# Forget logits of a two-layer attention block as a product group of their own, and one rotary key for both row halves

### What is the reference?

```python
def first_block(x, ...):
    for l in range(DEPTH):                                   # 2
        h = _rms_norm(x, norm_g[l])
        proj = jnp.einsum('bsd,dn->bsn', h, w_in[l])
        (a_q, a_k, a_v, a_f, a_gate, b_cq, b_ckv, b_krope, b_gate,
         c_q, c_k, c_v, c_gate) = jnp.split(proj, IN_OFFSETS, axis=-1)
        logf = jax.nn.log_sigmoid((a_f + b_forget[l]).astype(jnp.float32))   # a_f: 6 columns
        cum_logf = jnp.cumsum(logf, axis=1)
        a_out = _fox_attention(a_q, a_k, a_v, cum_logf)      # scores less the key's cum_logf
        ...
        k_rope = _rope(b_krope[:, :, None, :], pos)[:, :, 0, :]   # 64 columns, shared by 6 heads
        b_out = _mla_attention(q_nope, q_rope, k_nope, k_rope, b_v)
        ...
        x = x + jnp.einsum('bsm,md->bsd', mixed, w_out[l])
```

### Which lines change?

The 6 forget columns of `w_in` move from the stream to the parameters (`w_f`, 16 tiles of 6 columns). VectorE splits them to head and tail once per layer (`prepare`), and TensorE multiplies them in a group of 48 products with 6-column weights behind token piece 6; the logits are then scaled, biased and summed behind pieces 6 and 8 instead of behind `kr`. The `kr` piece, now the 64 key columns twice, moves behind the A heads. The rotation gives the key in both row halves with one product, like the query tiles, and a B score takes only the 64 rows that belong to its head. `ncum` has 6 rows instead of 128. `x_rows` of layer 0 moves from token piece 7 to 5.

```diff
 for _name, _n in (("norm_g", 16), ("qn_g", 4), ("kvn_g", 2), ("b_forget", 1),
-                  ("subln_g", 1), ("lam_init", 1), ("one_minus", 1)):
+                  ("subln_g", 1), ("lam_init", 1), ("one_minus", 1), ("w_f", 96)):
...
-        out[n] = 0.0
-        out[n].reshape(P, KT, P)[:, :, 0:B_ROPE + 6] = wi[:, :, np.concatenate([r(bkr, B_ROPE), r(af, 6)])]
-        n += 1
...
-        for c in feats:
+        krope = np.concatenate([r(bkr, 64), r(bkr, 64)])
+        for c in feats + [krope]:
...
+        put("w_f", l, w_in[l][:, 2304:2310].reshape(KT, P, 6).transpose(1, 0, 2).reshape(P, KT * 6))
...
-STEP_RANK = {"score": 1, "gated": 2, "gate": 3, "ada_turn": 5, "ada": 8, "soft": 9, "mixed": 10}
+STEP_RANK = {"score": 1, "gated": 2, "gate": 3, "ada": 8, "soft": 9, "mixed": 10}
...
-    return repeated_column(ident[:, B_ROPE + h:B_ROPE + h + 1])
+    return repeated_column(ident[0:6, h:h + 1])
...
-    pieces += [("feat", "kr", 0)]
     for h in range(6):
         pieces += [("feat", "aq", h), ("feat", "ak", h), ("feat", "ag", h)]
-    pieces += [("low", 0), ("low", 1), ("low", 2), ("lowv", 0)]
+    pieces += [("feat", "kr", 0), ("low", 0), ("low", 1), ("low", 2), ("lowv", 0)]
...
-        if piece == ("feat", "kr", 0):
-            out += [(i, ("forget",)), (i + 1, ("cumsum",))]
+        if i == 6:
+            out.append((i, ("forget",)))
+        if i == 8:
+            out.append((i, ("cumsum",)))
...
-    return steps
+    return [("prepare",)] + steps
...
-              ("tok", 1, 3): [("x_rows",)],
+              ("tok", 1, 1): [("x_rows",)],
...
-    ncum = sb("ncum", [P, T])
+    ncum = sb("ncum", [6, T])
...
-        return nope_k[B_ROPE:B_ROPE + 6, n, :]
+        return nope_k[0:6, n, :]
...
-        pool.memset(ncum[:, :], 0.0).then_inc(sem["zeroed"], 1)
-        pool.memset(late_key[:, :], 0.0).then_inc(sem["zeroed"], 1)
...
+                elif kind == "forget":
+                    pe.wait_ge(sem["forget_weights"], at("forget_weights", 0, l))
+                    ps = bank_for(pe, s, l)
+                    for k in range(KT):
+                        ins = three(ps[0:6, 0:T], wf_head[:, 6 * k:6 * k + 6], wf_tail[:, 6 * k:6 * k + 6],
+                                    h_head[:, k, :], h_tail[:, k, :], k == 0, k == KT - 1)
+                    ins.then_inc(full_sem(s, l), 1)
                 elif kind == "rope":
...
-                    if j == 3:
-
-                        for matrix, cols in ((swap, slice(0, T)), (ident, slice(T, 2 * T))):
-                            for out in (slice(0, B_ROPE), slice(B_ROPE, P)):
-                                ins = pe.matmul(ps[out, cols], matrix[:, 0:B_ROPE], rope[:, 3, :], start=True,
-                                                stop=True, skip_group_check=True)
-                        ins.then_inc(full_sem(s, l), 1)
-                    else:
-                        pe.matmul(ps[:, 0:T], swap, rope[:, j, :], start=True, stop=True)\
-                            .then_inc(full_sem(s, l), 1)
+                    pe.matmul(ps[:, 0:T], swap, rope[:, j, :], start=True, stop=True)\
+                        .then_inc(full_sem(s, l), 1)
...
-                        rope_key = late_key[:, :] if h % 2 else rope[:, 3, :]
-                        pairs = [(nope_q[:, h, :], nope_k[:, h, :]), (rope[:, h // 2, :], rope_key)]
+                        r = slice(64 * (h % 2), 64 * (h % 2) + 64)
+                        pairs = [(nope_q[:, h, :], nope_k[:, h, :]), (rope[r, h // 2, :], rope[r, 3, :])]
...
                 elif kind == "rel":
+                    dve.wait_ge(sem["decay"], at("decay", 0, l))
...
+                elif kind == "prepare":
+                    wf = par_of("w_f", l)
+                    chain.link(dve.tensor_copy(wf_head[:, :], wf))
+                    dve.tensor_tensor(wf_tail[:, :], wf, wf_head[:, :].bitcast(F32), ALU.subtract)\
+                       .then_inc(sem["forget_weights"], 1)
...
-                    dve.wait_ge(sem["rel_out"], 16)
-                    freed(dve, ("feat", "kr", 0), l)
-                    logits = rope[B_ROPE:B_ROPE + 6, 3, :]
-                    bias = par_of("b_forget", l)[B_ROPE:B_ROPE + 6, :]
-                    dve.tensor_scalar(f_row(1), logits, bias, 0.0, ALU.add, ALU.min)
-                    chain.link(dve.tensor_scalar(f_row(0), logits, bias, None, ALU.add))
+                    ps = full(dve, s, l)
+                    freed(dve, ("x_rows",), l)
+                    if l:
+                        dve.wait_ge(sem["rel_out"], 16)
+                    dve.tensor_tensor(f_row(0), ps[0:6, 0:T], rrow[0:6, :], ALU.mult).then_inc(free_sem(s, l), 1)
+                    freed(dve, s, l)
+                    bias = par_of("b_forget", l)[0:6, :]
+                    dve.tensor_scalar(f_row(1), f_row(0), bias, 0.0, ALU.add, ALU.min)
+                    chain.link(dve.tensor_scalar(f_row(0), f_row(0), bias, None, ALU.add))
...
-                    if j < 3:
-                        dve.tensor_tensor(o_c[:, 0, :], ps[:, 0:T], sin, ALU.mult).then_inc(free_sem(s, l), 1)
-                        chain.link(dve.tensor_tensor(o_c[:, 1, :], rope[:, j, :], cos, ALU.mult))
-                        dve.tensor_tensor(rope[:, j, :], o_c[:, 0, :], o_c[:, 1, :], ALU.add)\
-                           .then_inc(sem["roped"], 1)
-                        continue
-
-                    lower, upper = slice(0, B_ROPE), slice(B_ROPE, P)
-                    dve.memset(rope[upper, 3, :], 0.0)
-                    dve.tensor_tensor(o_c[:, 0, :], ps[:, 0:T], sin, ALU.mult)
-                    chain.link(dve.tensor_tensor(o_c[:, 1, :], ps[:, T:2 * T], cos, ALU.mult))
-                    dve.tensor_tensor(rope[lower, 3, :], o_c[lower, 0, :], o_c[lower, 1, :], ALU.add)\
-                       .then_inc(free_sem(s, l), 1)
-                    dve.tensor_tensor(late_key[upper, :], o_c[upper, 0, :], o_c[upper, 1, :], ALU.add)\
+                    dve.tensor_tensor(o_c[:, 0, :], ps[:, 0:T], sin, ALU.mult).then_inc(free_sem(s, l), 1)
+                    chain.link(dve.tensor_tensor(o_c[:, 1, :], rope[:, j, :], cos, ALU.mult))
+                    dve.tensor_tensor(rope[:, j, :], o_c[:, 0, :], o_c[:, 1, :], ALU.add)\
                        .then_inc(sem["roped"], 1)
```

More of the change, by code:

```diff
@@ L209, in out_weights, with first_parameters @@
     return n
-def first_parameters(norm_g, qn_g, kvn_g, b_forget, lams, subln_g):
+def first_parameters(norm_g, qn_g, kvn_g, b_forget, lams, subln_g, w_in):
     par = np.zeros((P, DEPTH, N_PAR), np.float32)
@@ L222, in first_parameters @@
         put("kvn_g", l, kvn_g[l].reshape(2, P).T)
-        put("b_forget", l, np.pad(b_forget[l], (B_ROPE, P - B_ROPE - 6))[:, None])
+        put("b_forget", l, np.pad(b_forget[l], (0, P - 6))[:, None])
         lam[:, l, :] = np.concatenate([v[l] for v in lams])[None, :]
@@ L439, in psum_plan @@
             take(s, 6)
-        elif kind in ("value", "subnorm"):
+        elif kind in ("value", "subnorm", "forget"):
             take(s, 7)
@@ L528, in first_block @@
                 tally.add("squared", ("gained", s[1], t), l)
+        elif kind == "prepare":
+            tally.add("forget_weights", 0, l)
         elif kind == "x_rows":
@@ L566, in first_block @@
     names = list(tally.order) + ["act_chain", "dve_chain", "pool_chain", "x_in0", "x_in1", "x_in2", "x_in3",
-                                 "par_in", "consts", "setup_act", "setup_dve", "rel_out", "rel_in", "bias", "zeroed"]
+                                 "par_in", "consts", "setup_act", "setup_dve", "rel_out", "rel_in", "bias"]
     for name in names:
@@ L585, in first_block @@
     c_bias = sb("c_bias", [P, 4, T])
-    late_key = sb("late_key", [P, T])
+    wf_head = sb("wf_head", [P, 96], F32R)
+    wf_tail = sb("wf_tail", [P, 96], F32R)
     diag = sb("diag", [P, 4, P])
@@ L1367, in _ @@
                     dve.wait_ge(sem["f_abs"], at("f_abs", 0, l))
-                    dve.wait_ge(sem["zeroed"], 2)
-                    dve.tensor_tensor_scan(out=ncum[B_ROPE:B_ROPE + 6, :], data0=f_row(4), data1=f_row(1), initial=0.0,
+                    dve.tensor_tensor_scan(out=ncum[:, :], data0=f_row(4), data1=f_row(1), initial=0.0,
                                            op0=ALU.add, op1=ALU.subtract).then_inc(sem["decay"], 1)
@@ L2753 @@
                                 [a["lambda_q1"], a["lambda_k1"], a["lambda_q2"], a["lambda_k2"]],
-                                a["diff_subln_g"])
+                                a["diff_subln_g"], a["w_in"])
     arrays = {
```

### What does the profiler show before the change?

How to read it: one execution, slowest core, us unless ns; L and a number is a source line. 1 busy time by engine, 2 the same in 40 slices (tenths; PEclk the granted TensorE clock), 3 DMA queues, 4 the chain that set the end, 5 groups by cost and what they waited for, 6 DMA issues and landing times. The chain is left out here.

```text
span 2336.9 us, 35928 instructions
## 1 busy us (share of the span) xinstructions
PE 2175.8 (93%) x14609; PEld 1667.4 (71%) x14609; DVE 1374.5 (59%) x2031; ACT 727.6 (31%) x1316; POOL 37.5 (2%) x64
## 2 busy tenths in 40 slices
PE   8999999999999999899999979998888888888886
PEld 6799999888999998798898755554444444444443
DVE  7868798988686989665555653333333333333334
ACT  5444454545344544466555420000000000000001
POOL 0000000000000000020000000000000000000000
PEclk9999999999999999899999989999999999999998
DMA  9978677888786778564443359999999999999996
GB/s 361 361 285 322 251 282 271 333 322 340 300 324 235 273 276 331 216 261 156 141 159 130 108 243 428 430 431 430 430 430 429 431 430 430 430 430 431 431 430 287
DMA packets 72498, 760.67 MB, mean 326 GB/s; under 512 B 8224, under 2 KB 11200, under 8 KB 13888
## 3 DMA queue, kind: packets, MB, share of 16 engines
q1 hardware_dynamic: 72240, 758.31, 81.1%
q10 hardware_dynamic: 144, 0.79, 0.1%
HBM read 756.12 MB, written 2.95 MB: 325 GB/s over the span
## 5 line engine op out<-in xcount | busy, mean ns | idle before, releaser
L1209 DVE TENSOR_TENSOR s_w_tail<-s_raw,s_w_head 128x1024 fp32r<-128x1024 f32 x292 | 343.7, 1218 | 21.2 <-ACT s_w_head L820 20.9
L820 ACT ACTIVATE s_w_head<-s_raw 128x1024 fp32r<-128x1024 f32 x292 | 294.4, 1052 | 168.4 <-DMA s_raw<-in_w 96.9
L996 PE MATMUL b_ps<-s_h_head,s_w_head 128*128 128x256 f32 x1184 | 344.7, 291 | 0.0
L997 PE MATMUL b_ps<-s_h_tail,s_w_head 128*128 128x256 f32 x1184 | 337.3, 285 | 0.0
L998 PE MATMUL b_ps<-s_h_head,s_w_tail 128*128 128x256 f32 x1184 | 337.2, 285 | 0.0
L1326 DVE SCALAR_TENSOR_TENSOR s_ada_acc<-s_raw,s_c_col,s_ada_acc 128x2048 f32<-128x2048 f32 x120 | 281.2, 2344 | 0.1
L2446 PE MATMUL b_ps<-s_raw,s_window 128*64 128x256 f32 x2048 | 227.6, 380 | 38.8 <-DMA s_raw<-in_w_up 20.7
L2446 PEld LDWEIGHTS b_ps<-s_raw,s_window 128*64 128x64 f32 x2048 | 155.2, 137 | 116.3 <-issue 30.7
L996 PEld LDWEIGHTS b_ps<-s_h_head,s_w_head 128*128 128x128 f32 x1184 | 229.6, 194 | 1.9 <-issue 1.4
L997 PEld LDWEIGHTS b_ps<-s_h_tail,s_w_head 128*128 128x128 f32 x1184 | 229.6, 194 | 0.5
L998 PEld LDWEIGHTS b_ps<-s_h_head,s_w_tail 128*128 128x128 f32 x1184 | 229.4, 194 | 0.0
(11 more groups left out here) (360 smaller groups left out, 3510.1 us busy)
## 6 DMA issues: line engine op xcount, KB each, us to landing
s_raw<-in_w SPq DMA_DIRECT2D x198, 1024.0 KB, 5.5
s_raw<-in_w_ada SPq DMA_DIRECT2D x128, 1024.0 KB, 6.7
s_raw<-in_w_gate SPq DMA_DIRECT2D x16, 4096.0 KB, 32.8
s_raw<-in_w_up SPq DMA_DIRECT2D x16, 4096.0 KB, 30.7
s_raw<-in_w_down SPq DMA_DIRECT2D x32, 2048.0 KB, 26.9
s_down<-in_w_down SPq DMA_DIRECT2D x16, 2048.0 KB, 28.3
s_spare<-in_w_gate SPq DMA_DIRECT2D x8, 4096.0 KB, 32.9
s_down<-in_w_gate SPq DMA_DIRECT2D x8, 4096.0 KB, 32.9
```

Source lines behind the costliest of these rows:

```text
L820: act.activation(w_head[:, g % SPLITS, cols], raw[:, ring, cols], ACT.Copy)\
L996: pe.matmul(out, head, m_head, start=first, stop=False, skip_group_check=True)
L997: pe.matmul(out, head, m_tail, start=False, stop=False, skip_group_check=True)
L1209: dve.tensor_tensor(w_tail[:, g % SPLITS, cols], raw[:, slot["w", g], cols], w_head[:, g % SPLITS, cols].bitcast(F32), ALU.subtract)\
```

### How long did it take before?

| | |
|---|---|
| time, median of 3 runs | 2337.26 us (2335.36 to 2338.52) |
| the profiled execution's own time | 2338.52 us |
| its span in the profile | 2336.9 us |
| mean granted TensorE clock | 0.983 |
| busy: TensorE (PE) | 2175.8 us, 93% |
| busy: VectorE (DVE) | 1374.5 us, 59% |
| busy: ScalarE (ACT) | 727.6 us, 31% |
| busy: GpSimd (POOL) | 37.5 us, 2% |
| DMA, mean rate over the span | 326 GB/s |

### What was predicted before the run?

TensorE was taken to bound the first block, where the change acts, with later stages passing the difference on: 11.5 - 1.5 - 2.6 + 0.3 = +7.7 us, 2337.3 + 7.7 = 2345.0 us, range 2339.5 to 2350.5.

### Did it help?

Change in run time: +1.1%.

| kernel | median, us | lowest to highest | ratio to before (95%) |
|---|---|---|---|
| before | 2336.72 | 2335.36 to 2338.52 | |
| after | 2361.89 | 2359.22 to 2364.84 | 1.0107 [1.0094, 1.0119] |

The change makes the kernel 25 us slower. The profiled executions differ by 21.6 us (spans 2336.9 and 2358.5 us) at the same mean granted clock, 0.983. In the trace of after the second block starts its first product group of 24 at 994.22 us, in that of before at 972.16 us: 22.1 us later. So the whole difference of the profiled executions is made in the first block, and the stages behind it pass it on.

The account below looks back on a forecast made before the run.

Parts of the forecast that it names:

- the one on the scores: A and B scores, first block: contractions of 64 and 6 rows instead of 128 move as many columns and save nothing.
- The forget group: Token stage, both layers: 48 added products per layer, 0.12 us apart, cost 5.8 us per layer, 11.5 us in both.
- The 1.5 us off for layer 0: Layer 0's token stage: slack against the transfers lets 1.5 us of the added 5.8 us be caught up.
- fall behind with the splits: Mid-stage: more than forecast comes if VectorE, waiting for the logits, falls behind with splits feeding TensorE and transfers; no size.
- The larger parameter load: Ahead of the first weights: the larger load adds an estimated 0.3 us.
- The rotation: Shared key, each layer: three of four full-precision rotations removed, 0.43 us each, save 1.3 us, 2.6 us in both.

### Why was the prediction wrong?

The prediction forecast 2345.0 us, 7.7 us more, and the kernel took 2361.9. The direction was right and the size was not; the measured time lies above the range.

**The step that failed** is the one on the scores: that their shorter contractions, 6 and 64 rows instead of 128, "move as many columns and save nothing", and so enter the sum with zero. They save nothing, and they cost 18.5 us. This is the main cause of the measured outcome. In each A and B score a product with 128 rows is followed by one with few rows, and that by one with 128 again, and each such change costs TensorE 0.19 us: 0.77 us for a score with four of them, in 24 scores. With the score products padded back to 128 rows and all else of the change kept, the kernel took 2343.3 us, 18.6 us less than with them; with few rows as the only edit to the kernel before, that kernel took 2353.3 us against 2335.95 us; with the same products in an order that halves the changes, the changed kernel took 2352.9 us, half way. With all score products padded, an A score takes 1.43 us from its first product to the second product of the piece behind it, and 2.20 us with few rows. A 70-row product in the place of one of the padded ones left it at 1.43 us, so it is the step between 128 rows and a product with 64 or fewer that costs, not any difference.

The Trainium skill states in "TensorEngine Tiling (Array Packing)", section "Key Properties": "Changing tiling mode (not just tile) drains the TensorE". The score rows agree with it, if products of 64 and 6 rows run in another mode than those of 128: 0.19 us for each change. That the 0.19 us are a drain is argued from this, not shown. The forget products with 6 weight columns show no such cost: the first starts 0.23 us behind the last 128-column product of 512 moving columns, which is the usual distance there.

**The profile of before could have shown it.** It has products of 64 rows, the C scores. The first two rows below are the A scores' and the C scores' products with 128 moving columns (groups by line and shape: busy us, mean ns):

```profile
L1150 PE MATMUL b_ps<-s_qk 128*128 128x128 f32 x24 | 4.6, 272 | 0.0
L1150 PE MATMUL b_ps<-s_qk 64*128 64x128 f32 x32 | 4.0, 322 | 0.0
```

And the timeline of before where a C score follows a piece and is followed by one, with the weight loads (PEld); the last column is the idle time ahead and its reason:

```profile
339.65 0.28 PE L997 MATMUL b_ps<-s_h_tail,s_w_head 128*128 128x256 f32 x1
...
339.77 0.28 PE L998 MATMUL b_ps<-s_h_head,s_w_tail 128*128 128x256 f32 x1
339.98 0.53 PEld L1150 LDWEIGHTS b_ps<-s_qk 64*128 64x128 f32 x8
339.98 0.93 PE L1150 MATMUL b_ps<-s_qk 64*128 64x128 f32 x8
340.84 0.19 PEld L996 LDWEIGHTS b_ps<-s_h_head,s_w_head 128*128 128x128 f32 x1 [0.33 <-issue]
```

The products of the piece start 0.12 us apart, but the first of 64 rows starts 0.21 us behind the last of 128, together with its own weight load instead of behind it. On the way back the load of the next weights stands idle for 0.33 us with nothing to wait for. Those are the marks of the change of row count. In before a C score has them at its two ends and the A and B scores have none; the change puts them between all the products of the A and B scores.

**The forget group** was sized right: 11.5 us were forecast for its 48 products in both layers, and 11.0 are measured by their rows, 0.114 us for each product. With 3 of its 48 products left (and 128 rows in the scores) the kernel took 2334.0 instead of 2343.3 us, 9.2 us for 45 of 48.

**The 1.5 us off for layer 0** was not there. The forecast let a part of the group be caught up, as TensorE stood idle for 2.9 us in the token stage, and it took that for slack against the transfers. The trace of before has one wait between 60 and 120 us, and it is not for a transfer: the products of the step `x_rows` wait for `s_diag` of VectorE until 64.97 us. In after the group stands behind another piece, and this wait is still there.

**The new place of `x_rows`**, two token pieces earlier, was priced at nothing, and the traces show a cost. The wait is 3.9 to 4.0 us in all five traces of kernels with the new place, and 2.9 and 2.1 us in the two with the old one. In each of the five the granted clock falls to half, 1.2 GHz, within 1.3 us of the end of this wait, for 3.4 us or more; in the two with the old place it stays at full speed, 2.4 GHz, from 17 to 126 us. A row for each kernel (window, its length, busy us of PE, PEld, DVE, ACT, POOL with instructions, granted clock, DMA share, GB/s; before, then after):

```profile
40.00:128.00 88.00, 85.08 (x437) 71.72 (x437) 76.48 (x79) 44.72 (x64) 2.05 (x5) 1.00 0.92 359
54.70:58.12 3.42, 3.42 (x10) 2.68 (x9) 3.17 (x3) 1.72 (x2) 0.00 (x0) 0.50 1.00 417
```

From the first token product to the first product of the A heads that stage took 101.3 us in before and 109.1 us in after, 7.8 us more. The group is 5.5 of them, the longer wait 1.0, and the 24 products behind the wait 1.6 (7.18 us instead of 5.57); the first pieces took 0.3 us less. No run moves `x_rows` alone, so that its place is the cause rests on the seven traces. VectorE did not fall behind with the splits: TensorE waited 1.2 us for them in this stage before and 1.3 us after.

**The larger parameter load** was given 0.3 us. The first token product started at 13.46 us in before and at 12.06 us in after, and between 11.7 and 13.5 us in all the traces, so no such delay shows.

**The rotation** was over-sized. The forecast priced each of the three removed products of the shared key like a 128-column one, 0.43 us, in sum 2.6 us for both layers. From the first rotation to the second product of the piece behind it before took 274.48 - 271.85 = 2.63 us and after 282.05 - 280.20 = 1.85 us, so 0.78 us per layer and 1.6 us in both. The rows of before, with the weight loads at the two ends of the key's products:

```profile
271.85 1.46 PE L1128 MATMUL b_ps<-s_mixed,s_c 128*128 128x256 f32 x6
273.24 0.20 PEld L1124 LDWEIGHTS b_ps<-s_mixed,s_c 128*64 128x64 f32 x4 [0.33 <-issue]
273.24 0.65 PE L1124 MATMUL b_ps<-s_mixed,s_c 128*64 128x256 f32 x4
273.72 0.60 PE L1124 MATMUL b_ps<-s_mixed,c_sb 128*64 128x256 f32 x4
274.25 0.19 PEld L996 LDWEIGHTS b_ps<-s_h_head,s_w_head 128*128 128x128 f32 x1 [0.39 <-issue]
274.25 0.39 PE L996 MATMUL b_ps<-s_h_head,s_w_head 128*128 128x256 f32 x1
274.48 0.28 PE L997 MATMUL b_ps<-s_h_tail,s_w_head 128*128 128x256 f32 x1
```

The six records of three products with 128 weight columns start 0.22 us apart, 0.43 us for a product. The eight records of the four products with 64 columns, which write the two halves of the result's rows in turn, take 1.08 us in all: they start in pairs, 0.01 us apart within a pair, so two products run at a time and the four cost about as much as two. That was in the trace of before. The idle weight loads ahead of them and behind them, 0.33 and 0.39 us with nothing to wait for, are the marks seen at the changes of row count, here at a change from 128 to 64 weight columns. By an estimate both changes together cost 0.35 us: two more steps of 0.216 us per record pair than the 1.85 us of after would be 2.28 us, and it took 2.63.

**The sum of the traces.** Scores 18.5, forget group 11.0, rotation -1.6: 27.9 us, where the first block of the profiled execution took 22.1 us more. Of what is left, the longer wait ahead of `x_rows` adds 1.0, the earlier first token product takes off 1.4, and two waits of TensorE of 0.81 us, ahead of the sums of `ada` in either layer, went away, 1.6 us in all. The largest part is the granted clock: from 17 us to the end of the first block it stood at half for 31.4 us in before and for 24.8 us in after. By the 1.6 us that 3.4 us at half cost behind `x_rows`, that is an estimated 3.1 us less. With these the sum is 22.8 us. The sums of `ada` in layer 1 show it (before, then after):

```profile
727.76 5.71 PE L1187 MATMUL b_ps<-c_sb,s_ada_acc 128*128 128x1 f32 x32 [0.81 <-ACT s_p_t L968]
748.26 4.31 PE L1187 MATMUL b_ps<-c_sb,s_ada_acc 128*128 128x1 f32 x32
```

The same 32 products take 1.4 us longer in before: the clock was granted at 0.50 from 729.13 to 739.37 us there, over most of them, and in after from 751.02 to 757.85 us, over the last third of their time. In the traces of the other kernels the first block had 24.8 to 37.5 us at half clock, so this difference is not shown to be the change's, and in the comparison of two single executions it may be chance. Which part of the change removed the two waits wasn't isolated. The medians differ by 25.2 us, 3 us more than the first blocks of the two traces; the runs of either kernel spread over 3 to 6 us.

That the forecast of 7.7 us is close to the 7.3 us that the kernel with padded scores takes over before is in part luck: the catch-up and the rotation were off in it, and the cost of the earlier `x_rows`, the waits that went away and the clock weren't in it.

### What carries over to other kernels?

Here padding a contraction with zeros to the 128 rows of its neighbours cost TensorE no time, and cutting it to 64 or 6 rows between products of 128 rows did, 2.20 us for a score instead of 1.43: count the changes of row count, not the rows. Where few-row products can't be padded, put them side by side, as one reordering gave half of the cost back. Before an idle time is counted as slack, look up what ended it: the 2.9 us of the token stage were one wait for VectorE, not for transfers. And before a term is set to zero for "the same columns", look for a product of the new shape in the profile of the kernel that is there, and at the distance to its neighbours.

### What did the runs show of the hardware?

- A change between a TensorE product with 128 rows and one with 64 or 6 rows costs 0.19 us (1.43, 1.81 and 2.20 us for a score with none, two and four changes); 70 rows beside 128 cost nothing.
- Products with 6 weight columns and 256 moving ones start 0.114 us apart, against 0.12 us with 128 weight columns, and going to them and back shows no extra distance.
- Full-precision products with 64 weight columns that write the two halves of the result's rows in turn ran two at a time: four took 1.08 us, where three with 128 columns took 1.46. At the change from 128 to 64 columns and back the weight loads stood idle for 0.33 and 0.39 us with nothing to wait for.
- After TensorE had stood idle for 3.9 us the granted clock fell to 0.50 for 3.4 us in after, and 24 products behind the wait took 7.18 us instead of 5.57; after 2.9 us idle in before it stayed at 1.00.
